# Splitting a step's FFN matmuls and value matmuls into two alternating halves on TensorE

**Profile.** The page is one execution under the profiler, slowest core; times in us unless marked ns, Lnnn a source line. Parts: engine busy times, 40 slices in busy tenths (PEclk is TensorE's granted clock), DMA queues, the critical chain, the costliest instruction groups (busy, mean ns, idle before and its releaser), DMA issues.

```text
span 3122.9 us, 48924 instructions; the slowest of 8 cores (3110.3 to 3122.9 us)
## 1 busy us (share of the span) xinstructions
PE 2411.0 (77%) x17286; PEld 1263.5 (40%) x17286; DVE 1336.9 (43%) x1614; ACT 1638.0 (52%) x1878; POOL 116.0 (4%) x226
## 2 busy tenths in 40 slices
PE   0343324324894689999999999999999899999988
PEld 0220101102542354554555555555555445555534
DVE  1545565564110334345435444533643544343443
ACT  1429375664113685655665665565566556556400
POOL 0000000000000000001001000000100100000000
PEclk9985656656996899999999999999999999999989
DMA  8520325160236423424433453342443344244242
GB/s 119 161 46 7 42 39 62 19 74 7 72 100 196 140 74 105 123 87 140 119 111 99 134 145 99 111 132 94 125 125 98 112 130 132 90 122 125 62 133 77
DMA packets 291144, 311.41 MB, mean 100 GB/s; under 512 B 29000, under 2 KB 235976, under 8 KB 288240
## 3 DMA queue, kind: packets, MB, share of 16 engines
q1 hardware_dynamic: 289328, 283.12, 30.8%
q0 software_dynamic: 1584, 25.17, 6.9%
HBM read 299.75 MB, written 58.30 MB: 115 GB/s over the span
## 4 chain that ended last, share of the span: by engine, by line
PE 58%; ACT 3%; DVE 3%; issue 3%; SPq 2%; POOL 0%; DMA 0%; DVEq 0%; ACTq 0%; POOLq 0%
PE ps_x L911 21%; PE ps_o L863 13%; PE ps_x L917 10%; PE ps_s L850 10%; PE ps_x L902 4%; ACT sb_PT L946 2%; DVE sb_PT L1026 1%; SPq L772 1%; PE ps_x L906 0%; SPq L757 0%; ACT sb_P L941 0%; DVE sb_ga L989 0%; DVE sb_oo L1036 0%; PE ps_x L850 0%; ACT sb_tg L954 0%
## 5 line engine op out<-in xcount | busy, mean ns | idle before, releaser
L946 ACT ACTIVATE sb_PT<-ps_s,sb_farb 128x1024 bf16<-128x1024 f32 x788 | 879.6, 1116 | 621.5 <-PE ps_s L850 620.9
L911 PE MATMUL ps_x<-sb_n2T,sb_wr 128*128 128x512 bf16 x2816 | 706.0, 384 | 16.0 <-DVE sb_ga L989 11.1
L863 PE MATMUL ps_o<-sb_vr,sb_PT 128*128 128x129 bf16 x8192 | 649.6, 223 | 13.5 <-DVE sb_PT L1026 9.4
L863 PEld LDWEIGHTS ps_o<-sb_vr,sb_PT 128*128 128x128 bf16 x8192 | 545.8, 99 | 256.6 <-issue 64.2
L850 PE MATMUL ps_s<-sb_qb,sb_kr 64*128 64x512 bf16 x1920 | 381.8, 393 | 87.5 <-DMA sb_vr<-v_s 41.3
L911 PEld LDWEIGHTS ps_x<-sb_n2T,sb_wr 128*128 128x128 bf16 x2816 | 236.4, 98 | 350.6 <-issue 143.2
L917 PE MATMUL ps_x<-sb_wd,sb_actT 128*128 128x512 bf16 x1408 | 348.1, 381 | 0.0
L989 DVE SCALAR_TENSOR_TENSOR sb_ga<-sb_tg,ps_x 128x512 f32<-128x512 f32 x176 | 120.7, 686 | 514.7 <-ACT sb_tg L954 514.7
L1026 DVE TENSOR_TENSOR sb_PT<-sb_P,sb_strip 128x1024 bf16<-128x1024 f32 x184 | 224.5, 1225 | 248.9 <-ACT sb_P L941 184.5
L941 ACT ACTIVATE sb_P<-ps_s 128x1024 f32<-128x1024 f32 x172 | 176.6, 1027 | 157.1 <-PE ps_s L850 150.5
L379 PE MATMUL ps_pz<-sb_XCb,sb_wbd 128*128 128x512 bf16 x64 | 37.2, 581 | 259.9 <-ACT sb_Rb L417 182.8
(11 more groups left out here) (106 smaller groups left out, 2079.4 us busy)
## 6 DMA issues: line engine op xcount, KB each, us to landing
sb_wr<-w_gate_b SPq DMA_DIRECT2D x88, 512.0 KB, 4.7
sb_wr<-w_up_b SPq DMA_DIRECT2D x88, 512.0 KB, 6.3
sb_vr<-v_s SPq DMA_DIRECT2D x128, 260.0 KB, 3.5
sb_kr<-k_s SPq DMA_DIRECT2D x128, 256.0 KB, 3.0
sb_strip<-gvx_scr SPq DMA_DIRECT2D x32, 576.5 KB, 5.1
sb_xt<-x SPq DMA_DIRECT2D x32, 512.0 KB, 3.5
sb_hblk<-x SPq DMA_DIRECT2D x32, 512.0 KB, 4.8
sb_wr<-w_out_b SPq DMA_DIRECT2D x32, 512.0 KB, 5.2
```

Source lines behind the costliest of these rows:

```text
L863: m = pe.matmul(out_region(k, r), lhsT=k.PT[g % NPT][:, w, s * P:(s + 1) * P], rhs=vc[:, kt % KT_CHUNK, 0:129], start=(kt == 0 and r % 3 = ...
L911: m = pe.matmul(bank(k, g), lhsT=slot[:].rearrange("p (j n) -> p j n", j=DC)[:, j, cols], rhs=k.n2T[:, j, :], start=(j == 0), stop=(j == D ...
L946: act.activation(out=k.PT[g % NPT][:], in_=src, func=AF.Exp, bias=k.farb[:, h, side:side + 1]).then_inc(k.s_p, 1)
```

**Starting point.**

| | us |
|---|---|
| time, median of 3 (lowest to highest) | 3117.51 (3117.06 to 3118.67) |
| profiled execution, its own time | 3123.9 |
| its span | 3122.9 |
| PE busy | 2411.0 (77%) |
| ACT busy | 1638.0 (52%) |
| DVE busy | 1336.9 (43%) |

**Task.**

```python
def one_block(args):
    q1_blk, q2_blk, start = args
    ...
    bias = table[bucket].transpose(2, 0, 1)[None]
    s1 = jnp.einsum('bhqd,bhkd->bhqk', q1_blk, k1).astype(jnp.float32) * scale + bias
    s2 = jnp.einsum('bhqd,bhkd->bhqk', q2_blk, k2).astype(jnp.float32) * scale + bias
    attn = jax.nn.softmax(s1, axis=-1) - lam * jax.nn.softmax(s2, axis=-1)
    return jnp.einsum('bhqk,bhkd->bhqd', attn.astype(v.dtype), v)
...
h = h + jnp.einsum('bse,ed->bsd', mixed, w_out[l])
n2 = rms_norm(h, ffn_norm_g[l])
g = jnp.einsum('bsd,df->bsf', n2, w_gate[l])
up = jnp.einsum('bsd,df->bsf', n2, w_up[l])
h = h + jnp.einsum('bsf,fd->bsd', jax.nn.silu(g) * up, w_down[l])
```

**Modification.** In each step the FFN pieces are listed one matmul (or unit of transposes) at a time. TensorE does the first half of them (rounded up), value matmuls 0 to 3, the remaining ones, and value matmuls 4 to 7. The instructions are the same ones; only their order inside a step changes. The wait for the exponentials of the step stands before value matmul 0 as before, and the signal that the step's values are done stays with matmul 7.

```diff
-    def values(g):
+    def value(g, r):
+
         u, kt = divmod(g, NT)
-        if is_near(g):
-            pe.wait_ge(k.s_mul, NEAR_BEFORE[g] + 1)
-        else:
-            pe.wait_ge(k.s_p, g + 1)
+        w, s = OUT[r]
+        if r == 0:
+            if is_near(g):
+                pe.wait_ge(k.s_mul, NEAR_BEFORE[g] + 1)
+            else:
+                pe.wait_ge(k.s_p, g + 1)
         vc = k.vr[g // KT_CHUNK % KVR]
-        for r, (w, s) in enumerate(OUT):
-            if kt == 0 and r % 3 == 0 and u:
-                pe.wait_ge(k.s_oo, 3 * (u - 1) + r // 3 + 1)
-            m = pe.matmul(out_region(k, r), lhsT=k.PT[g % NPT][:, w, s * P:(s + 1) * P], rhs=vc[:, kt % KT_CHUNK, 0:129],
-                          start=(kt == 0 and r % 3 == 0), stop=(kt == NT - 1 and r in (2, 5, 7)))
-        m.then_inc(k.s_pv, 1)
+        if kt == 0 and r % 3 == 0 and u:
+            pe.wait_ge(k.s_oo, 3 * (u - 1) + r // 3 + 1)
+        m = pe.matmul(out_region(k, r), lhsT=k.PT[g % NPT][:, w, s * P:(s + 1) * P], rhs=vc[:, kt % KT_CHUNK, 0:129],
+                      start=(kt == 0 and r % 3 == 0), stop=(kt == NT - 1 and r in (2, 5, 7)))
+        if r == 7:
+            m.then_inc(k.s_pv, 1)
...
     for step in range(PLAN.steps):
         if step < NSTEP:
             scores(step)
-        for g, m0, m1 in PLAN.pieces.get(step, ()):
-            piece(g, m0, m1)
-        if LAG <= step < NSTEP + LAG:
-            values(step - LAG)
+        units = [(g, m) for g, m0, m1 in PLAN.pieces.get(step, ()) for m in range(m0, m1)]
+        done = 0
+        for r in range(8):
+            while r % 4 == 0 and done < len(units) and (r or done * 2 < len(units)):
+                g, m = units[done]
+                piece(g, m, m + 1)
+                done += 1
+            if LAG <= step < NSTEP + LAG:
+                value(step - LAG, r)
```

**Forecast.** The prediction took TensorE to bound the kernel where the change acts. Added turns sum to 0 and seam waits to 28 x 0.1 = 3 us, so it expected 3120 us, between 3113 and 3130, no change by the 0.2% bound.

**Outcome.** The edit hardly moved the run time (+0.29%).

Over all 8 executions of each, the changed kernel took 3128.65 us in the median against 3118.88 us for the kernel before. In some executions the four cores of one die show a lower granted clock and a longer span, so the other figures here use the rest: the medians are then 3127.67 us (6 executions) against 3118.67 us (7), and the ratio is 1.0029 with a 95% interval of 1.0017 to 1.0042. That is 5 to 13 us slower, and clear of zero. The profiled execution took 3127.36 us with a span of 3126.3 us. Instruction counts are the same; PE busy is 2406.3 us, DVE 1337.9 and ACT 1638.1.

What follows compares the result with a forecast made beforehand.

Steps and rivals of the forecast that it cites:

- the added turns between FFN and value matmuls: On TensorE in some 890 steps, one more turn each way between values and FFN; claimed to cost 0 in sum.
- four transposes followed at once by a 512-column matmul: Trace evidence on TensorE: the matmul begins 0.23 us after the transposes, four times 57 ns, leaving nothing for the turn.
- The rival of an exposed weight load of about 0.1 us at each turn: On TensorE, each added turn exposes a weight load: 890 x 0.1 = 89 us, giving 3206 us; chance of any slower kernel 0.27.
- the earlier value matmuls bite at the seams: The first value matmul starts about 0.44 us earlier; claimed to matter only at the 28 unit seams with FFN work.
- The size of the wait: TensorE's wait at a seam for VectorE's second copy: 0 to 0.3 us, about 0.1 in the mean, 28 x 0.1 = 3 us.
- the end of the second copy: On VectorE at a seam, claimed about 1.1 to 1.2 us after the last value matmul's start plus its latency.
- value matmuls 6 and 7: Last value matmuls of a step on TensorE; claimed to stand where they stood, as does the signal freeing the probabilities.

**Why the prediction was right in its range and wrong in the size of one term.**

The prediction said 3120 us, no change, within 3113 to 3130. The measured 3128.65 us lies inside the range, near its upper end, but the kernel is slower by 0.29% (0.17 to 0.42). The prediction called up to 0.2% no change and gave a slower kernel a chance of 0.27.

**The main cause of the measured outcome is a wait at the seam, the first step of a unit's values.** The eight value matmuls of a step are numbered 0 to 7. At a seam number 0, 3 and 6 each need one of VectorE's three copies of the old unit's results to be done. The changed order brings value matmul 3 to TensorE 0.44 us earlier, 0.27 us before the second copy releases it, and TensorE stands still for 0.27 us at an ordinary seam. When only the seam steps were split, and all others left in the old order, the wait appeared in full: 0.27 us a seam, 6.7 us in sum, and a median core span of 3121.5 us against 3111.8 us for the kernel before and 3121.8 us for the changed one (each the median over groups of four cores whose granted clock was 0.896 or more). When only the seam steps were put back, it was gone: 0.3 us in sum, core span 3112.2 us. Putting the second FFN group ahead of value matmul 3 instead of 4 at the seams also removed it (core span 3111.3 us). Moving the first value matmul of the seams earlier by two more FFN matmuls made it 0.70 us a seam, and value matmul 3 started at the same 1.57 us behind the old unit's last value matmul.

**That the added turns between FFN and value matmuls are free: right.** It was argued from four transposes followed at once by a 512-column matmul. The changed kernel's ordinary step takes 1.96 us like the old one, with two more turns in it. With 31 of 32 steps split and only the seam step in the old order, a unit took 63.73 us, the same as before the change; a turn's cost is below what the trace resolves. TensorE: Matmul & The Clock Gate, section Step-by-step: what each phase is for, of the Trainium skill states that TensorE pulls weight loads ahead of matmuls in flight; this case's trace agrees, as the weight loads of the values begin about 0.2 us ahead of their first matmul (1860.31 against 1860.52 us on core 0 of the kernel before).

**The rival of an exposed weight load of about 0.1 us at each turn, 3206 us: refuted** by the same numbers.

**That the earlier value matmuls bite at the seams: right.** With the seam steps alone put back, the loss of 10 us in core span fell to 0.4 us. The counts were a little high, 28 seams and some 890 steps: the plan has FFN work in the seam step of 26 units, and two or more pieces to split in 844 steps.

**The size of the wait, 0 to 0.3 us at a seam and 0.1 us in the mean, 3 us in sum: the mean was mis-sized.** It measured 0.27 us at an ordinary seam and 7.0 us over 27 seams. The 0.1 us was taken from the range without a working. The prediction put the end of the second copy at 1.1 to 1.2 us behind the old unit's last value matmul plus a latency that it gave no figure. The end is at 1.42 us behind that matmul's start: the first copy starts 0.40 us behind it, the second 0.48 us after the first, and it takes 0.55 us. Another 0.15 us passes from the copy's end to the start of the released matmul, so 1.57; the prediction had no term for it. It also moved value matmul 3 from 1.6 to 1.15 us, where the old trace has it at 1.73, and so TensorE could have it at 1.30; this error of 0.15 us went the other way and made the wait longer. With its own 1.15 us and the measured 1.57 us the wait would have come out at 0.42 us, so that its range held owes something to errors that offset each other. Both chains stood in the old trace: near 1859 us of core 0 the copies begin at 1859.35, and the last of the eight value matmuls that begin at 1858.56 starts 0.40 us later, at 1858.96.

**That value matmuls 6 and 7, and with 7 the signal that frees the probabilities, stand where they stood: wrong by the same 0.27 us** (2.17 and 2.23 us behind the old unit's last value matmul, against 1.90 and 1.96), since everything in the step behind matmul 3 shifts with it.

The 7.0 us of the seams cover most of the 9.0 us between the medians 3127.67 and 3118.67 us. The rest also comes with the order of the seam step, as the core spans above show, but not within it. Taken step by step (median core of each), the steps other than seams took 4.3 us more than before in the changed kernel's profiled execution, 4.2 us with the seams alone split, and 0.5 us more and 0.6 us less in the two kernels whose seams don't wait. What these steps wait for was not traced.

**What to carry to other kernels.**

When instructions are moved inside a step, list every wait in it, also those that fire once in 32 steps, and for each compare arrival with release on one time axis: end of the producer, start of the consumer's engine, every copy's start and end, and the time from the last end to the released start. A reorder that is free in 31 steps can cost all that it costs in the one step left. Where two buffers are released one after the other, put the independent work just ahead of the first use of the later one: at the seam, three value matmuls, then FFN, then five cost nothing here, four and four cost 0.27 us. It gained nothing over the old order either (core span 3111.3 us against 3111.8).

For short waits of TensorE read the starts, not the waits view: a wait of 0.27 us per seam showed there as 2.3 us more in sum (3.9 against 1.6) over a stretch where the starts had moved by 6.8.

**What the runs showed of the hardware that was not expected.**

- A released matmul started 0.15 us after the end of the copy it waited for, for the first copy (0.96 to 1.10 us behind the old unit's last value matmul, with one FFN matmul ahead of the values) and for the second (1.42 to 1.57) alike.
- VectorE's three copies from PSUM last 0.56, 0.55 and 0.42 us in the trace (387, 387 and 258 columns) and start 0.48 and 0.47 us apart: consecutive ones are drawn overlapping by 0.08 us.
- VectorE's first copy starts 0.40 us after the start of the last 129-column matmul that it waits for.
